# Two alternating sets of raw expert weights, index copies ahead of the indirect transfers, and the output moved ahead of two weight parts

**Profile.** How to read it: one execution, slowest core, us unless ns; L and a number is a source line. 1 busy time by engine, 2 the same in 40 slices (tenths; PEclk the granted TensorE clock), 3 DMA queues, 4 the chain that set the end, 5 groups by cost and what they waited for, 6 DMA issues and landing times.

```text
span 1691.4 us, 23484 instructions
## 1 busy us (share of the span) xinstructions
PE 1604.0 (95%) x8417; PEld 1313.5 (78%) x8417; DVE 1047.4 (62%) x1259; ACT 764.4 (45%) x812; POOL 566.6 (33%) x452
## 2 busy tenths in 40 slices
PE   7999999999999999997999998999999999999993
PEld 6888777778877788886888877778787787777772
DVE  5311355565656425435555556788888888888885
ACT  4310242332332322214232222677777777777773
POOL 2311354352553404320001102234434443454334
PEclk9999999999999999999999999999999999999996
DMA  7221332332130414327433351899999999999986
GB/s 255 91 97 69 127 116 78 113 93 76 60 119 32 134 38 141 127 97 271 160 128 112 112 214 74 320 356 369 370 368 365 372 368 369 369 377 366 367 290 236
DMA packets 111571, 346.43 MB, mean 205 GB/s; under 512 B 16076, under 2 KB 44924, under 8 KB 85776
## 3 DMA queue, kind: packets, MB, share of 16 engines
q1 hardware_dynamic: 101072, 327.08, 52.5%
q0 software_dynamic: 10432, 18.45, 4.2%
HBM read 301.90 MB, written 65.34 MB: 217 GB/s over the span
## 4 chain that ended last, share of the span: by engine, by line
PE 24%; DMA 14%; DVE 5%; POOL 4%; issue 4%; ACT 2%; SPq 0%; POOLq 0%; ACTq 0%; DVEq 0%
DMA we_raw<-in_w_experts 6%; DMA x_nat<-h_mid,gather_at 5%; DVE we_lo L2004 3%; PE banks_ffn L1324 2%; PE banks_ffn L1326 2%; PE banks_ffn L1325 2%; PE banks_ffn L1840 2%; PE banks_ffn L1841 2%; PE banks_ffn L1842 2%; PE banks_ffn L1311 2%; PE banks_ffn L1312 2%; PE banks_ffn L1313 2%; POOL x_mid L2089 2%; PE banks_ffn L1318 1%; PE banks_ffn L1858 1%
## 5 line engine op out<-in xcount | busy, mean ns | idle before, releaser
L2004 DVE TENSOR_TENSOR we_lo<-we_raw,we_hi 128x2048 fp32r<-128x2048 f32 x192 | 432.6, 2287 | 54.0 <-ACT we_hi L1907 50.9
L1907 ACT ACTIVATE we_hi<-we_raw 128x2048 fp32r<-128x2048 f32 x186 | 353.0, 1916 | 85.6 <-PE banks_ffn L1842 63.9
L994 PE MATMUL p_bank<-w_hi,ht_hi 128*128 128x512 f32 x640 | 272.8, 426 | 3.3 <-POOL w_lo L922 1.6
L996 PE MATMUL p_bank<-w_hi,ht_lo 128*128 128x512 f32 x640 | 253.0, 395 | 0.0
L995 PE MATMUL p_bank<-w_lo,ht_hi 128*128 128x512 f32 x640 | 252.0, 394 | 0.0
L1840 PE MATMUL banks_ffn<-we_hi,x_hi 128*128 128x512 f32 x512 | 206.1, 403 | 1.4 <-DVE x_lo L2008 1.4
L954 POOL TENSOR_TENSOR beta<-beta,prod 128x512 f32<-128x512 f32 (+3 forms) x120 | 129.8, 1094 | 223.1 <-DVE prod L806 223.1
L1842 PE MATMUL banks_ffn<-we_hi,x_lo 128*128 128x512 f32 x512 | 200.7, 392 | 0.0
L1841 PE MATMUL banks_ffn<-we_lo,x_hi 128*128 128x512 f32 x512 | 200.3, 391 | 0.0
L806 DVE TENSOR_TENSOR_SCAN prod<-keep,prod 128x512 f32<-128x512 f32 (+3 forms) x120 | 128.5, 1100 | 84.0 <-ACT keep L643 76.7
L744 DVE COPY stage<-p_bank 128x512 f32<-128x512 f32 x80 | 55.0, 687 | 153.8 <-PE p_bank L996 147.9
(11 more groups left out here) (348 smaller groups left out, 2852.0 us busy)
## 6 DMA issues: line engine op xcount, KB each, us to landing
we_raw<-in_w_experts SPq DMA_DIRECT2D x192, 1024.0 KB, 10.9
w_raw<-in_w_main SPq DMA_DIRECT2D x80, 256.0 KB, 4.7
projected<-stage SPq DMA_DIRECT2D x80, 256.0 KB, 2.0
gates<-projected SPq DMA_DIRECT2D x9, 1024.0 KB, 5.1
qkvr<-projected SPq DMA_DIRECT2D x9, 768.0 KB, 4.4
o_nat<-mixed SPq DMA_DIRECT2D x9, 512.0 KB, 3.4
x_mid<-x_new SPq DMA_DIRECT2D x9, 512.0 KB, 2.9
h_mid<-h_new SPq DMA_DIRECT2D x9, 512.0 KB, 2.6
```

Of the source, the lines that this page charges most:

```text
L994: pe.matmul(out, ht_hi[:, k, rows], w_hi[:, j], start=(k == 0), stop=False)
L996: last = pe.matmul(out, ht_lo[:, k, rows], w_hi[:, j], start=False, stop=(k == KD - 1))
L1907: act.activation(w_hi[:, j], w_raw[:, j], ACT.Copy).then_inc(high[j], 1)
L2004: dve.tensor_tensor(w_lo[:, j], w_raw[:, j], w_hi[:, j].bitcast(F32), ALU.subtract).then_inc(split[j], 1)
```

**Starting point.**

| what | value |
|---|---|
| median of three runs (lowest, highest) | 1697.44 us (1696.78, 1699.58) |
| the profiled execution's own time | 1693.17 us |
| its span in the profile | 1691.4 us |
| mean granted TensorE clock | 0.984 |
| TensorE matmuls busy over the span | 1604.0 us (95%) |
| VectorE, ScalarE, GpSimd busy over the span | 1047.4, 764.4, 566.6 us |
| window 1200 to 1400 us: TensorE, VectorE, ScalarE busy | 194.41, 170.81, 152.76 us |
| same window: transfers' busy share and rate | 0.99, 368 GB/s |
| window 1040 to 1080 us: transfers' busy share and rate | 0.42, 157 GB/s |
| high part of a piece (ScalarE, line 1907) | 1916 ns |
| low part of a piece (VectorE, line 2004) | 2287 ns |
| loads of expert weights, first after block 0 | issued from 1063.92 us |

**Task.**

```python
D_MODEL, N_EXPERTS, TOP_K, D_EXPERT, MOE_BLOCK = 1024, 32, 2, 512, 128

def routed_experts(h, expert_idx, expert_w, w_gate, w_up, w_down):
    # rows are sorted by expert and padded to blocks of 128
    ...
    xb = h[slot_tok].reshape(n_blocks, MOE_BLOCK, h.shape[1])
    def run_block(args):
        xblk, e = args
        return (jax.nn.silu(xblk @ w_gate[e]) * (xblk @ w_up[e])) @ w_down[e]
    yb = lax.map(run_block, (xb, block_e)).reshape(P, h.shape[1])
    y_sorted = yb[dest] * expert_w.reshape(A)[order][:, None]
    return jax.ops.segment_sum(y_sorted, tok_sorted, num_segments=T).astype(h.dtype)
# then x = x + routed_experts(...), and a final RMSNorm
```

**Change tried.** Two sets of raw weights take turns, one for even and one for odd blocks, and the low part is written over the raw piece that it is made from; the high parts keep one buffer. A piece of block b is loaded once TensorE has used the same piece of block b - 2. The loads of block 1 are issued once the output of the merge and its last rows are made. The block count is rounded up to an even number, and the loops take two blocks each turn. GpSimd copies the indices of the next scatter and the next gather behind the transfers of the present ones, waiting for the transfers that read the old indices. ScalarE moves the output of block i - 2 ahead of the high parts of D1 and G0. The final rows go to another place and are loaded in one go.

```diff
-    w_raw = s.expert_raw
+    ODD_AT = 2 * KD * D + 24 * N
     w_hi = s.place(nc, "we_hi", [P, 6, 4 * N], F32R, 2 * KD * D)
-    w_lo = s.place(nc, "we_lo", [P, 6, 4 * N], F32R, 2 * KD * D + 24 * N)
+
+    w_raw = (s.expert_raw, s.place(nc, "we_raw_odd", [P, 6, 4 * N], F32, ODD_AT))
+    w_lo = (s.place(nc, "we_lo", [P, 6, 4 * N], F32R, 0), s.place(nc, "we_lo_odd", [P, 6, 4 * N], F32R, ODD_AT))
...
-    def load_piece(sp, j, b, expert, piece=None):
-
-        sp.wait_ge(split[j], b + 1)
-        _, source = expert_piece(s, io, j if piece is None else piece, expert)
-        sp.dma_start(w_raw[:, j], source).then_inc(loaded[j], 16)
+        pairs = engine.value_load(s.owner[0:1, BLOCKS + 1:BLOCKS + 2], min_val=0, max_val=(BLOCKS + 1 - EXPERTS) // 2)
+        return pairs * 2 + EXPERTS
+
+    def load_piece(sp, j, odd, expert):
+        _, source = expert_piece(s, io, j, expert)
+        sp.dma_start(w_raw[odd][:, j], source).then_inc(loaded[odd][j], 16)
+
+    def load_gates(sp, b, odd, expert):
+
+        for j in (G0, U0, G1, U1):
+            sp.wait_ge(gu_used, b * 4 + (j - 3))
+            load_piece(sp, j, odd, expert)
+
+    def load_downs(sp, b, odd, expert):
+        for j in (D0, D1):
+            sp.wait_ge(d_used, b * 2 + (j - 5))
+            load_piece(sp, j, odd, expert)
...
     def sync(sp):
+        sp.wait_ge(link.out_done, TILES)
+        sp.wait_ge(link.x_done, TILES)
+        for j in range(6):
+            load_piece(sp, j, 1, 1)
         sp.wait_ge(link.scattered, 16 * 2 * TILES)
         sp.dma_start(table[:], io["slot_table"][0:EXPERTS * P, :].rearrange("(b p) a -> b p a", p=P)).then_inc(table_in, 16)
 
-        sp.wait_ge(first_gathered, 16)
-        sp.wait_ge(gathered, 16)
-        for b in (1, 2):
-            for j in (G0, U0, G1, U1):
-                load_piece(sp, j, b, b)
+        load_gates(sp, 2, 0, 2)
+        load_gates(sp, 3, 1, 3)
+        load_downs(sp, 2, 0, 2)
         end = count_of(sp)
-        with sp.Fori(1, end - 2) as i:
-
-            now, later = owner_of(sp, i), owner_of(sp, i + 2)
-            for j, b, expert in ((D0, i, now), (D1, i, now), (G0, i + 2, later), (U0, i + 2, later),
-                                 (G1, i + 2, later), (U1, i + 2, later)):
-                load_piece(sp, j, b, expert)
-        expert = owner_of(sp, end - 2)
-        for j in (D0, D1):
-            load_piece(sp, j, end - 2, expert)
-        expert = owner_of(sp, end - 1)
-        for j, piece in ((G0, D0), (U0, D1)):
-            load_piece(sp, j, end, expert, piece)
-
-        for j in (G1, U1):
-            sp.wait_ge(split[j], end + 1)
+        with sp.Fori(4, end, 2) as i:
+            for b, odd in ((i, 0), (i + 1, 1)):
+                load_gates(sp, b, odd, owner_of(sp, b))
+                load_downs(sp, b - 1, 1 - odd, owner_of(sp, b - 1))
+        load_downs(sp, end - 1, 1, owner_of(sp, end - 1))
+
+        sp.wait_ge(gu_used, end * 4)
         sp.sem_inc(rows_begun, 1)
         sp.wait_ge(y_scattered, end * 16 - 32)
         sp.sem_inc(rows_begun, 1)
-        link.load_rows(sp, range(5))
-        for j in (D0, D1):
-            sp.wait_ge(split[j], end)
-        sp.sem_inc(rows_begun, 1)
-        link.load_rows(sp, range(5, TILES))
+        link.load_rows(sp, range(TILES))
 
...
-    def gate_up(pe, i, rows_next=x_nat):
+    def gate_up(pe, i, odd, rows_next=x_nat):
...
                 pe.matmul(out, x_hi[:, k], w_hi[:, j, cols], start=(k == 0), stop=False)
-                pe.matmul(out, x_hi[:, k], w_lo[:, j, cols], start=False, stop=False)
+                pe.matmul(out, x_hi[:, k], w_lo[odd][:, j, cols], start=False, stop=False)
                 last = pe.matmul(out, x_lo[:, k], w_hi[:, j, cols], start=False, stop=(k == KD - 1))
...
-    def down(pe, i, slots=(D0, D1), ahead=0, moved=True):
+    def down(pe, i, odd, last_block=False):
         pe.wait_ge(a_low, i + 1)
-        if moved:
+        if not last_block:
             pe.wait_ge(y_moved, i + 1)
-        for half, j in enumerate(slots):
-            pe.wait_ge(split[j], i + 2 + ahead)
+        for half, j in enumerate((G0, U0) if last_block else (D0, D1)):
+            pe.wait_ge(split[j], i + (3 if last_block else 2))
             for kk in range(2):
                 k = half * 2 + kk
                 for n in range(2):
                     cols = slice(kk * D + n * N, kk * D + (n + 1) * N)
                     out = y[:, n * N:(n + 1) * N]
                     pe.matmul(out, a_hi[:, k], w_hi[:, j, cols], start=(k == 0), stop=False)
-                    pe.matmul(out, a_hi[:, k], w_lo[:, j, cols], start=False, stop=False)
+                    pe.matmul(out, a_hi[:, k], w_lo[odd][:, D0 + half, cols], start=False, stop=False)
                     last = pe.matmul(out, a_lo[:, k], w_hi[:, j, cols], start=False, stop=(k == FK - 1))
             last.then_inc(d_used, 1)
...
-        with pe.Fori(2, end - 1) as i:
-            gate_up(pe, i)
-            down(pe, i - 1)
-            turn_hidden(pe, i)
-        gate_up(pe, end - 1, rows_next=None)
+        with pe.Fori(2, end - 2, 2) as i:
+            for b, odd in ((i, 0), (i + 1, 1)):
+                gate_up(pe, b, odd)
+                down(pe, b - 1, 1 - odd)
+                turn_hidden(pe, b)
+        gate_up(pe, end - 2, 0)
+        down(pe, end - 3, 1)
+        turn_hidden(pe, end - 2)
+        gate_up(pe, end - 1, 1, rows_next=None)
         link.spread_rows(pe, banks[:, 7, 0:P])
-        down(pe, end - 2)
+        down(pe, end - 2, 0)
         turn_hidden(pe, end - 1)
 
         link.shared_rows(pe, y_out, turn_x)
-        down(pe, end - 1, (G0, U0), 1, moved=False)
-
-    def high_part(act, j, b):
-        act.wait_ge(loaded[j], b * 16)
+        down(pe, end - 1, 1, last_block=True)
...
+    def high_part(act, j, b, odd):
+        act.wait_ge(loaded[odd][j], b * 8 + (16 - 8 * odd))
         if j < D0:
             act.wait_ge(gu_used, b * 4 + (j + 1))
         else:
             act.wait_ge(d_used, b * 2 + (j - D0 + 1))
-        act.activation(w_hi[:, j], w_raw[:, j], ACT.Copy).then_inc(high[j], 1)
+        act.activation(w_hi[:, j], w_raw[odd][:, j], ACT.Copy).then_inc(high[j], 1)
+
+    def last_high(act, j, slot, end):
+
+        act.wait_ge(loaded[1][j], end * 8)
+        act.wait_ge(gu_used, end * 4 + (slot + 1))
+        act.activation(w_hi[:, slot], w_raw[1][:, j], ACT.Copy).then_inc(high[slot], 1)
 
...
-    def block_act(act, i, before=True, y_before=True, first_y=False, more=True, first_down=False):
+    def block_act(act, i, odd, before=True, y_before=True, first_y=False, more=True, first_down=False):
         if before:
             hidden_high(act, i - 1)
+            if y_before:
+                move_y(act, i - 2, first_y)
             if first_down:
                 first_high(act, D1)
             else:
-                high_part(act, D1, i - 1)
+                high_part(act, D1, i - 1, 1 - odd)
         if more:
-            high_part(act, G0, i + 1)
-        if y_before:
-            move_y(act, i - 2, first_y)
-        if more:
-            high_part(act, U0, i + 1)
-            high_part(act, G1, i + 1)
+            high_part(act, G0, i + 1, 1 - odd)
+            high_part(act, U0, i + 1, 1 - odd)
+            high_part(act, G1, i + 1, 1 - odd)
         open_gate(act, i)
         if more:
             rows_high(act, i + 1)
-            high_part(act, U1, i + 1)
+            high_part(act, U1, i + 1, 1 - odd)
         if not before:
             first_high(act, D0)
         else:
-            high_part(act, D0, i)
+            high_part(act, D0, i, odd)
 
...
-    def low_part(dve, j, b):
-        dve.wait_ge(high[j], b + 1)
-        dve.tensor_tensor(w_lo[:, j], w_raw[:, j], w_hi[:, j].bitcast(F32), ALU.subtract).then_inc(split[j], 1)
+    def low_part(dve, j, b, odd, slot=None):
+        slot = j if slot is None else slot
+        dve.wait_ge(high[slot], b + 1)
+        dve.tensor_tensor(w_lo[odd][:, j], w_raw[odd][:, j], w_hi[:, slot].bitcast(F32),
+                          ALU.subtract).then_inc(split[slot], 1)
 
     def rows_low(dve, i):
         dve.wait_ge(x_high, i + 1)
@@ -2017,38 +2032,38 @@
         dve.wait_ge(a_high, i + 1)
...
@@ -2073,18 +2088,28 @@
             pool.indirect_dma_start(rows, None, io["h_mid"], bass.IndirectOffsetOnAxis(ap=at, axis=0),
                                     bounds_check=last_frame, oob_is_err=False).then_inc(done, 16)
 
+        def set_gather(pool, i):
+
+            pool.wait_ge(gathered, i * 16 - 16)
+            pool.tensor_copy(gather_at[:], frame[:, bass.ds(i, 1)]).then_inc(gather_set, 1)
+
         def gather(pool, i):
 
+            pool.wait_ge(gather_set, i - 1)
             pool.wait_ge(x_turned, i)
-            pool.tensor_copy(gather_at[:], frame[:, bass.ds(i, 1)]).then_inc(gather_set, 1)
-            pool.wait_ge(gather_set, i - 1)
             pool.sem_inc(gather_begun, 1)
             gather_rows(pool, gather_at[:], x_nat)
 
+        def set_scatter(pool, i, first=False):
+
```

(124 more changed lines are left out.)

**Forecast.** The prediction took the expert stage to be bound by TensorE's work, about 17.95 us a block, plus a late gather. Removing 28 waits of 0.62 us (17 us), less 1 to 2 us, gave 1697.4 - 16 = 1681 us, range 1674 to 1693.

**Outcome.** New time over old: 0.9942, so faster.

The kernel after the change takes 1684.56 us, the median of six runs (1682.51 to 1687.93); six runs of the kernel before beside it have a median of 1695.2 us. The ratio of their times is 0.9942, with a 95% interval of 0.9927 to 0.9958, which is 9.8 us less by the ratio (the two medians lie 10.6 us apart). The profiled execution took 1686.34 us, with a span of 1684.6 us; the profiled one of the kernel before took 1693.17 us. So the two profiles lie 6.8 us apart, less than the medians.

A forecast was written before the change was run, and what follows sets the result against it.

The forecast's parts named there:

- TensorE waits for a late gather, and the change takes the wait away: Expert stage: gather stands behind output move, index copies and scatter; change starts it some 8 us earlier, ending the wait.
- 28 blocks gain 0.62 us each, 17 us: Expert stage: TensorE's 0.62 us wait a block for gathered rows goes in all 28 blocks, 17 us.
- A lag of the transfers of 0.35 us a block, 10 us at the end, fits into the room of the second set: Expert stage: transfers need 18.3 us a block against TensorE's 17.95; each load has about 18 us, so the lag fits.
- TensorE's busy share as its distance from full use: Expert stage, 1100 to 1640 us: TensorE busy for 97%, so the stage is its work, about 17.95 us a block, plus late gather.
- Loading block 1 early: Before the expert stage: second set lets block 1 load in the slack before 1063 us, so each load has about 18 us.
- The way to slower, a round of GpSimd of 17.5 us and more: Copies wait for landings: GpSimd's round is 17.5 us, or 19.0 with a 13.5 us landing, giving 1709 us; slower 0.06.
- 1 to 2 us of the gain lost at the ends of the loops: Ends of the expert stage's loops: 1 to 2 us taken off the 17 us gain.
- The time itself: Whole kernel: 1697.4 - 16 = 1681 us, range 1674 to 1693; faster by over 0.2% at 0.87.

**Why the prediction had the direction right and the gain too large.**

The main cause of the measured outcome: the transfers bound the expert stage, before the change and after it. The change gives TensorE enough weights in advance to run for 12 blocks at its own 17.72 us a block, 0.71 us less than the 18.43 us before (8.5 us in all); then the advance is used up, and the last 16 blocks take 18.66 us, what their transfers take, as they did before (18.62 us). With half of the weight bytes left out, the kernel after took 1667.65 us and the kernel before 1667.8 us, each with 17.72 us a block to the end: with the transfers at 0.67 to 0.69 of their time, the change is worth nothing.

Point by point:

- **TensorE waits for a late gather, and the change takes the wait away.** The wait went as forecast. TensorE's wait for the gathered rows fell from 16.8 us in 500 us to 0.0. The gather was issued 1.9 us behind the high part of the next rows (1411.26 and 1409.35 us) and is now issued 5.2 us ahead of it (1198.90 and 1204.05 us): 7.1 us earlier, where 8 us were forecast. What failed is the reading that the stage is TensorE's work plus this wait: the wait was a sign of the load on the transfers, not a bound of its own. With the new orders on GpSimd and ScalarE put on the one set of weights, it went as well, ScalarE waited 105.3 us for weights in its place, and the kernel took 1696.02 us beside 1695.1 us.
- **28 blocks gain 0.62 us each, 17 us.** This is the term that was mis-sized. Twelve blocks gained 0.71 us each and sixteen nothing.
- **A lag of the transfers of 0.35 us a block, 10 us at the end, fits into the room of the second set.** This is the step that failed. It set 18.3 us of transfers, worked out from bytes at full share, against 17.95 us of TensorE. By its own figures it should have been 18.4 us (0.99 of 18.58 us), a lag of 0.44 us and 12 us at the end. The runs showed 18.66 and 17.72 us, a lag of 0.94 us a block, which would be 26 us over 28 blocks. In the 12 fast blocks it is 11.3 us, and a load's time to landing rose over them from 9.7 to about 23 us, by 13 us. That is the room that there was, and the kernel used it up at 1328 us, in the middle of the stage. The transfers' time was set too short and TensorE's too long, and both made the lag look small. The transfers had a share of 0.99 already and moved 366 to 370 GB/s; the kernel after moves 372 to 373 GB/s at 1.00, so full share brought 2% at most, and the later blocks bring more rows, whose gathers and scatters take 12.8% of the transfers' time in 1350 to 1600 us for 11.8% in 1200 to 1350 us. TensorE's own time was taken as the period less 0.62 us of visible wait, where the kernel's blocks lost 0.8 us (18.54 us on average against 17.72). Matmul records overlap: one is recorded as 0.39 us long while the next starts 0.23 us behind it, so the last one ahead of a wait counts some 0.16 us of the lost time as busy.
- **TensorE's busy share as its distance from full use.** The prediction read that TensorE was busy for 97%. In 1350 to 1600 us the kernel before had matmuls busy for 96.7% (241.71 of 250 us) and weight loads for 79.0% (197.57 us). At 17.72 us a block, with half of the bytes left out, the weight loads are busy for 83.1% (207.78 us), and 79.0 / 83.1 is 0.951, which gives 17.72 / 0.951 = 18.6 us a block, as measured (18.62); the matmuls' row gives 18.3. In 1100 to 1350 us the two rows give 18.5 and 18.4 us for the measured 18.43, too near to tell them apart. The Trainium skill says, in Perfetto Trace Analysis, Identifying the Most-Contended Engine, that the matmul row's busy share is not a good measure because matmuls are pipelined, and to use the kernel's rate of arithmetic and the share of the weight loads; by that rule, the second half of this stage agrees and the first half doesn't decide.
- **Loading block 1 early.** It was given as what makes room. With those loads put back behind the first gathers the kernel took 1687.86 us, 2.4 to 3.3 us more at overlapping intervals. The early start is mostly spent at once: the transfers were busy for 0.65 of 1063 to 1100 us, and for 0.92 when the loads came late. Most of the room comes from issuing a load two blocks ahead.
- **The way to slower, a round of GpSimd of 17.5 us and more.** It didn't come. The gather's landing rose from 9.5 to 12.1 us, but the two copies that were counted at 4.6 us took 0.18 us each, and GpSimd waits 3 us a block for TensorE or the output before the scatter.
- **1 to 2 us of the gain lost at the ends of the loops.** In the profiles it is 1.1 us: the part behind the last block gave 0.8 us, the part ahead of block 3 took 1.9 us more. That start lies at 1110.7 to 1113.6 us in the three profiles with one set of weights and at 1113.1 to 1116.0 us in the four with two, and the later starts go mostly with a lower mean granted clock of the execution (0.983 and 0.984 for 1115.4 to 1116.0 us, 0.985 and 0.986 for 1110.7 to 1113.3 us). So it isn't put down to the change. The whole gain doesn't come from the clock: at an equal mean clock of 0.987 the kernel before took 1692.49 to 1692.80 us and the kernel after 1682.85 us.
- **The time itself.** 1681 us was forecast and 1684.56 us measured, nearer than the gain (16 us forecast, 9.8 measured). This is in part luck: the forecast started from 1697.4 us, the median of three runs, and the kernel before has a median of 1695.2 us in six.

What is open: with the two sets of weights and the early loads, but the old orders on GpSimd and ScalarE, the kernel took 1688.86 us (ratio 0.9964), more of a gain than had been expected, while TensorE still waited 13.4 us for the gathered rows. The profile has 18.40 us in the first 12 blocks and 18.48 us in the last 16. An estimate accounts for it: if the transfers need 18.66 us a block, 522.5 us for the 28, the stage can be shorter only by what the loads fall behind, and that is seen in how much a load's time to landing rises from 1100 to 1600 us. With the two sets alone it rises from 9.5 to 16.7 us, which gives 515.3 us for the measured 516.5. The same sum gives 519.8 us for the kernel before (measured 519.1), 521.3 for the new orders alone (522.4), 511.1 with block 1 loaded late (513.0) and 509.0 for the kernel after (511.2). So the old orders spend half of the room that two sets lend, and the new orders spend all of it. No run was made to test this sum, and the profiled execution of the two sets alone was 4 us slower than that kernel's median. Nor was the index copy parted from the output's move.

On the queues: with the change a weight load's time to landing doubled (11.3 to 23 us) and the gather's, which goes over GpSimd's own queue, rose by a quarter (9.5 to 12.1 us). Even this quarter doesn't go with the longer queue of weights. With the old orders, the second set took the weights' landing from 11.4 to some 16.7 us (1350 to 1600 us), and the gather's median over 1100 to 1600 us is 9.9 us without it and 10.0 with it. With the new orders the weights' landing is 14.2 us on one set and 23 us on two, and the gather's is 12.2 and 12.0 us. So the gather's rise goes with the new orders; why was not tested. The Trainium skill states, in DMA: Bandwidth & Descriptors, Queues, rings and completion order, that each transfer engine takes turns between the queues that have work, a packet at a time; by that rule a longer queue of weights should hardly delay the gather, and the trace agrees. The same page says, under Issuing engines are not separate DMA queues, that all of them run on the same 16 engines and interleave, and the two kernels with half of the bytes agree: the gather landed in 5.2 to 6.2 us.

**What to carry to other kernels.**

Where the transfers are busy nearly all the time (0.97 to 1.00 of the stage here), count their bytes before believing the wait that ends last: a late small transfer may only be the sign of a full queue, and a better order then moves the wait (here from the gather to the weights, for no gain). A second set of buffers doesn't raise a bound of the transfers; it lends an advance, worth (the transfers' time less the engine's time) for as many blocks as the room lasts, so work out room divided by lag per block, here 13 us by 0.94 us or about 14 blocks of 28, of which the kernel ran 12. To test such a bound, leave out half of the bytes and keep every instruction.

**What the runs showed of the hardware.**

- A copy of 128x1 int32 on GpSimd had a median of 2.2 us in the kernel before, where it stands right ahead of or behind an indirect transfer (1.78 to 2.22 us for the scatter's indices, 0.74 to 2.78 for the gather's), and 0.18 us in the kernel after, where it follows a wait for a landing. Where a copy took 0.74 us, the gather's instruction behind it took 2.8 us instead of 1.05 (1314.55 and 1316.14 us), so some of the 2 us can move from one to the other. The load of the transfers isn't the cause: with half of the weight bytes the old order still has 2.2 us. Nor does a wait ahead of the copy always make it short: with half of the bytes and the new order some took up to 2.3 us. What the 2 us are was not tested.
- For the same bytes a block, the transfers' share and rate were 0.97 and 364 GB/s with one set of buffers and the new orders, 0.99 and 366 to 370 GB/s with one set and the old orders, and 1.00 and 372 to 373 GB/s with two sets and the new orders.
- The indirect gather under full load lands in 9.5 to 12.3 us, and in 5.2 to 6.2 us with the transfers at 0.67 to 0.69. A weight load's queue twice as long didn't lengthen it.
- With the loads' rows cut from 8 KB to 4 KB, SyncE's queue moved 340 GB/s in its own share of the transfers' time (44.48 MB in 52.3% of 250 us) against 391 (84.95 MB in 87.0%), so half of the bytes took 0.6 of the time. The load of the transfers was lower as well, and the two were not parted.
